# Dilated queries and keys and the merged rows' first half turned by transposing transfers, output products ordered by half

### Which function is being tuned?

```python
def hybrid_layer(x, ...):
    proj = rmsnorm(x, norm_g) @ w_in
    (a_b, a_c, a_x, a_z, c_q, c_kv, k_pe, b_z, dq, dk, dv, c_z, gate_pre) = jnp.split(proj, SPLIT_POINTS, axis=-1)
    y_a = ...                                   # short convolution, 512 features
    y_b = ... * jax.nn.silu(b_z)                # latent attention, 8 heads, 512 features
    dq = rmsnorm(dq.reshape(B, S, 3, 8, 64), dil_q_norm_g[:, None, :])
    dk = rmsnorm(dk.reshape(B, S, 3, 8, 64), dil_k_norm_g[:, None, :])
    ...                                         # per group: dilated attention of dq, dk, dv
    y_c = o_c * jax.nn.silu(c_z)                # 512 features
    g_a, g_b, g_c = jnp.split(jax.nn.sigmoid(gate_pre + b_gate), 3, axis=-1)
    merged = g_a * (y_a @ w_out_a) + g_b * (y_b @ w_out_b) + g_c * (y_c @ w_out_c)
    return x + merged @ w_o
```

### What does the change do?

The queries and keys of the dilated groups (six jobs a layer) and the first half of the merged rows (one job a layer) join the attention units' way: they are packed into planes by ScalarE, turned by a transposing transfer and joined by VectorE. `turn_dil` is gone, and `turn_merged` turns the second half alone. One set of planes serves all sixteen jobs of a layer, one after another. VectorE's join of a query writes straight into the attention's order; the keys are joined into `probs_t` first, and ScalarE then copies them with a gain that holds the gains of queries and keys both. The output products are ordered by half of the columns, all three branches of the first half before the second, with the weight tiles in the same order. The slots 6 and 7 of the ring come back into use two and four tiles later at the end of a layer.

```diff
         wins += [(4, at + 19, after + 8, at + 15), (5, at + 107, after + 88, at + 103),
-                 (6, at + 103, after + 51, at + 99), (7, at + 103, after + 56, at + 95)]
+                 (6, at + 103, after + 51, at + 101), (7, at + 103, after + 56, at + 99)]
...
+        MERGED_SWAP_AT = 107
+        DIL_SWAP_AT = (22, 32, 36, 40, 44, 48)
+        LAYER_SWAPS = {At(LAYER_AT, l, LAYER_TILES) + 52 + 15 * u // 4: unit_job(u, l)
+                       for l in range(LAYERS) for u in range(UNITS_LAYER)}
+        LAYER_SWAPS.update({At(LAYER_AT, l, LAYER_TILES) + MERGED_SWAP_AT: merged_job(l) for l in range(LAYERS)})
+        LAYER_SWAPS.update({At(LAYER_AT, l, LAYER_TILES) + at: dil_job(j, l)
+                            for l in range(LAYERS) for j, at in enumerate(DIL_SWAP_AT)})
...
-                if t in UNIT_SWAPS:
-                    sp.wait_ge(probs_packed, UNIT_SWAPS[t])
+                if t in LAYER_SWAPS:
+                    sp.wait_ge(planes_packed, LAYER_SWAPS[t])
                     sp.dma_start_transpose(swapped.rearrange("p (b s) -> p b s", s=P), planes[:, :]
-                                           ).then_inc(probs_swapped, 16)
+                                           ).then_inc(planes_swapped, 16)
...
                 def dil_evict(j):
 
-                    z = norm[:, (j + 1) % 2, :].rearrange("p (t n) -> p t n", t=TOK)
-                    if j >= 2:
-
-                        act.wait_ge(dil_turned, At(j - 1, l, 6))
                     if j == 1:
                         act.wait_ge(lora_turned, At(1, l, 1))
-                    act.activation(z, pair(fill_of(1 + j)), ACT.Copy).then_inc(act_freed, 1)
+                    if j >= 2:
+                        act.wait_ge(planes_packed, dil_job(j - 2, l))
+                    act.activation(sorted_rows(norm[:, (j + 1) % 2, :]),
+                                   pair(fill_of(1 + j)).rearrange("p t (f s) -> p t f s", s=P), ACT.Copy
+                                   ).then_inc(act_freed, 1)
+
+                def merged_pack():
+
+                    act.wait_ge(merged_ready, At(4, l, 4))
+                    act.wait_ge(planes_joined, merged_job(l) - 1)
+                    words = merged2.bitcast(U16).rearrange("p t (h f s w) -> p h w t f s", h=2, s=P, w=2)
+                    dst = planes.rearrange("p (w f t s) -> p w t f s", w=2, f=4, t=TOK)
+                    for w in range(2):
+                        ins = act.activation(dst[:, w], words[:, 0, w], ACT.Copy)
+                    ins.then_inc(planes_packed, 1)
...
-                def dil_copy(j):
-
-                    act.wait_ge(dil_turned, At(j + 1, l, 6))
-                    dst, g = (dil_q, j) if j < 3 else (dil_k, j - 3)
-                    gain = lp[:, (L_DQ, L_DK)[j // 3] + g:(L_DQ, L_DK)[j // 3] + g + 1]
-                    turned = wide(4, 1024).rearrange("p (f s) -> p f s", f=4)
-                    dst = dst[:, 4 * g:4 * g + 4, :]
-                    if j < 3:
-                        dst = dst.rearrange("p f (h r a) -> p (f h) r a", r=STRIDE, a=SUB)
...
+                def planes_pack(job, words):
+
+                    if job > 1:
+                        act.wait_ge(planes_joined, job - 1)
+                    act.activation(by_plane(planes), by_word(words.bitcast(U16)), ACT.Copy).then_inc(planes_packed, 1)
+
+                def dil_pack(j):
+
+                    act.wait_ge(dil_normed, At(j + 1, l, 6))
+                    planes_pack(dil_job(j, l), norm[:, (j + 1) % 2, :])
+
+                def key_gain(j):
+
+                    act.wait_ge(planes_joined, dil_job(j, l))
+                    g = j - DIL_GROUPS
+                    dst = dil_k[:, 4 * g:4 * g + 4, :]
+                    turned = probs_t.rearrange("p (f s) -> p f s", f=4)
+                    if g:
                         dst = dst.rearrange("p f (r a) -> p f r a", r=STRIDE)
                         turned = turned.rearrange("p f (a r) -> p f r a", r=STRIDE)
-                    act.activation(dst, turned, ACT.Copy, scale=gain).then_inc(dil_copied, 1)
+                    act.activation(dst, turned, ACT.Copy, scale=lp[:, L_DK + g:L_DK + g + 1]).then_inc(dil_copied, 1)
...
-                    if 5 <= c <= 8:
-                        dil_copy(c - 3)
+                    if 7 <= c <= 9:
+                        key_gain(c - 4)
+                    if 4 <= c <= 8:
+                        dil_pack(c - 3)
...
+                    if c == LAYER_CHUNKS + 1:
+                        merged_pack()
...
                         dil_evict(1)
-                        dil_copy(0)
+                        dil_pack(0)
...
-                act.wait_ge(merged_turned, At(3, l, 2))
-                bank_copies(x_hi, 0, wide(4, 1024), 0.5, merged_hi)
+                act.wait_ge(planes_joined, merged_job(l))
+                bank_copies(x_hi, 0, probs_t, 0.5, merged_hi)
                 refill(t + 3)
                 refill(t + 4)
-                act.wait_ge(merged_turned, At(4, l, 2))
+                act.wait_ge(merged_turned, At(3, l, 1))
...
-                step.mark(dve.tensor_scalar(lp[:, L_DQ:L_DQ + 3], lp[:, L_DQ:L_DQ + 3], HEAD ** -0.5, None, ALU.mult))
+                step.mark(dve.scalar_tensor_tensor(lp[:, L_DK:L_DK + 3], lp[:, L_DQ:L_DQ + 3], HEAD ** -0.5,
+                                                   lp[:, L_DK:L_DK + 3], ALU.mult, ALU.mult))
...
+                def merged_join():
+
+                    dve.wait_ge(planes_swapped, 16 * merged_job(l))
+                    dve.tensor_copy(by_word(probs_t.bitcast(U16)), by_plane(swapped)).then_inc(planes_joined, 1)
...
                 def probs_join(u):
 
-                    dve.wait_ge(probs_swapped, 16 * unit_count(u, l))
+                    dve.wait_ge(planes_swapped, 16 * unit_job(u, l))
                     dve.wait_ge(values_ready, At(UB + u, l, UNITS_LAYER))
-                    dve.tensor_copy(by_word(probs_t.bitcast(U16)), by_plane(swapped)).then_inc(probs_joined, 1)
+                    if u == 0:
+                        dve.wait_ge(dil_copied, At(3, l, 3))
+                    dve.tensor_copy(by_word(probs_t.bitcast(U16)), by_plane(swapped)).then_inc(planes_joined, 1)
+
+                def dil_join(j):
+
+                    dve.wait_ge(planes_swapped, 16 * dil_job(j, l))
+                    if j >= DIL_GROUPS:
+                        dve.wait_ge(values_ready, At(UB, l, UNITS_LAYER))
+                        if j > DIL_GROUPS:
+                            dve.wait_ge(dil_copied, At(j - DIL_GROUPS, l, 3))
+                        dve.tensor_copy(by_word(probs_t.bitcast(U16)), by_plane(swapped)).then_inc(planes_joined, 1)
+                        return
+                    dst = dil_q[:, 4 * j:4 * j + 4, :].rearrange("p f s -> p (f s)").bitcast(U16)
+                    dst = dst.rearrange("p (f r a h) -> p h f r a", f=8, r=STRIDE, h=2)
+                    src = swapped.rearrange("p (h f a r) -> p h f r a", h=2, f=8, r=STRIDE)
+                    for h in range(2):
+                        ins = dve.tensor_copy(dst[:, h], src[:, h])
+                    ins.then_inc(planes_joined, 1)
...
+                    if 4 <= c <= 9:
+                        dil_join(c - 4)
...
                 dve.wait_ge(weights_used, t)
-                add_product(1, 1)
+                add_product(3)
                 refill(t, 1)
+                merged_join()
                 dve.wait_ge(weights_used, t + 2)
-                add_product(2, 0)
+                add_product(4)
                 refill(t + 1)
-                bank_rests(x_lo, x_hi, 0, wide(4, 1024), 0.5, merged_hi, At(4, l, 4), merged_lo)
+                bank_rests(x_lo, x_hi, 0, probs_t, 0.5, merged_hi, At(4, l, 4), merged_lo)
                 refill(t + 2)
                 refill(t + 3)
                 dve.wait_ge(weights_used, t + 4)
-                add_product(2, 1)
+                add_product(5)
...
-                def turn_dil(j):
-
-                    pe.wait_ge(dil_normed, At(j + 1, l, 6))
-                    if j == 0:
-                        pe.wait_ge(lora_lo, At(3, l, 3))
-                    else:
-                        pe.wait_ge(dil_copied, At(j, l, 6))
-                    if j == 1:
-                        pe.wait_ge(up_copied, At(2, l, 2))
-                    z = norm[:, (j + 1) % 2, :].rearrange("p (t n) -> p t n", t=TOK)
-                    for f in range(4):
-                        for tok in range(TOK):
-                            ins = turn(wide(4, 1024)[:, f * SEQ + tok * P:f * SEQ + (tok + 1) * P],
-                                       z[:, tok, f * P:(f + 1) * P])
-                    ins.then_inc(dil_turned, 1)
...
-                        if 5 <= c <= 7 and q == 1 or c == 8 and q == 0:
-                            turn_dil(c - 3)
                         if c == 8 and q == 1:
                             pe.wait_ge(mla_ready, At(1, l, 1))
+                            pe.wait_ge(up_copied, At(2, l, 2))
```

(109 more changed lines are left out.)

8 lines of the change are left out of this document (1 added, 7 removed).

### Where does the old version spend its time?

How to read it: one execution, slowest core, us unless ns; L and a number is a source line. 1 busy time by engine, 2 the same in 40 slices (tenths; PEclk the granted TensorE clock), 3 DMA queues, 4 the chain that set the end, 5 groups by cost and what they waited for, 6 DMA issues and landing times.

```text
span 1279.4 us, 17875 instructions
## 1 busy us (share of the span) xinstructions
PE 1273.8 (100%) x7124; PEld 1080.9 (84%) x7124; DVE 903.1 (71%) x1032; ACT 764.8 (60%) x1008; POOL 87.1 (7%) x77
## 2 busy tenths in 40 slices
PE   9999999999999999999999999999999999999999
PEld 7888888987778888888888999888888889998887
DVE  6577556687978755557668578966876767688575
ACT  6676545568746566645766765654467667556441
POOL 0000000000001000000343000000012620000000
PEclk9999999999999999999999999999999999999999
DMA  9676637542476876654565666576657565558562
GB/s 343 236 286 230 216 109 250 166 126 78 142 246 206 272 224 208 205 186 147 179 201 164 198 183 196 173 224 180 199 181 230 153 217 190 158 157 231 181 197 82
DMA packets 119298, 248.03 MB, mean 194 GB/s; under 512 B 62000, under 2 KB 62128, under 8 KB 119088
## 3 DMA queue, kind: packets, MB, share of 16 engines
q1 hardware_dynamic: 116400, 238.06, 58.1%
q10 hardware_dynamic: 2816, 8.84, 2.0%
HBM read 232.19 MB, written 1.05 MB: 182 GB/s over the span
## 4 chain that ended last, share of the span: by engine, by line
PE 92%; DVE 4%; ACT 2%; DMA 1%; issue 1%; POOL 0%; SPq 0%; ACTq 0%; another core or an unknown queue 0%; POOLq 0%; DVEq 0%
PE psum L2064 23%; PE psum L2085 23%; PE psum L2065 23%; PE psum L2070 5%; PE psum L2117 5%; PE psum L2071 5%; PE psum L2132 3%; PE psum L2263 2%; DMA raw<-weights 1%; PE psum L2517 1%; DVE w_lo L1295 1%; PE psum L2363 1%; PE psum L2503 0%; ACT w_hi L678 0%; DVE y_lo L1295 0%
## 5 line engine op out<-in xcount | busy, mean ns | idle before, releaser
L1295 DVE TENSOR_TENSOR w_lo<-raw,w_hi 128x1024 fp32r<-128x1024 f32 x219 | 265.3, 1221 | 136.0 <-ACT w_hi L678 134.5
L678 ACT ACTIVATE w_hi<-raw 128x1024 fp32r<-128x1024 f32 x219 | 229.4, 1055 | 137.7 <-PE psum L2085 90.6
L2064 PE MATMUL psum<-w_hi,x_hi 128*128 128x512 f32 x552 | 217.6, 394 | 0.3 <-ACT w_hi L678 0.3
L2065 PE MATMUL psum<-w_hi,x_lo 128*128 128x512 f32 x552 | 214.7, 389 | 0.0
L1295 DVE TENSOR_TENSOR y_lo<-raw,y_hi 128x1024 fp32r<-128x1024 f32 x139 | 168.8, 1221 | 59.0 <-ACT y_hi L678 58.1
L678 ACT ACTIVATE y_hi<-raw 128x1024 fp32r<-128x1024 f32 x139 | 146.2, 1055 | 71.8 <-PE psum L2085 37.6
L2085 PE MATMUL psum<-w_lo,x_hi 128*128 128x512 f32 x552 | 170.0, 389 | 0.0
L2064 PE MATMUL psum<-y_hi,x_hi 128*128 128x512 f32 (+1 forms) x376 | 148.0, 394 | 0.0
L2065 PE MATMUL psum<-y_hi,x_lo 128*128 128x512 f32 (+1 forms) x376 | 146.3, 389 | 0.0
L2064 PEld LDWEIGHTS psum<-w_hi,x_hi 128*128 128x128 f32 x552 | 103.8, 188 | 23.6 <-issue 2.6
L2085 PEld LDWEIGHTS psum<-w_lo,x_hi 128*128 128x128 f32 x552 | 103.7, 188 | 21.7 <-DVE w_lo L1295 0.4
(11 more groups left out here) (225 smaller groups left out, 2306.4 us busy)
## 6 DMA issues: line engine op xcount, KB each, us to landing
raw<-weights SPq DMA_DIRECT2D x406, 512.0 KB, 4.3
probs<-weights SPq DMA_DIRECT2D x8, 512.0 KB, 5.3
probs_t<-weights SPq DMA_DIRECT2D x8, 512.0 KB, 5.5
arena<-gains ACTq DMA_DIRECT2D x7, 512.0 KB, 4.5
arena<-gate_bias ACTq DMA_DIRECT2D x2, 1536.0 KB, 7.7
norm<-x_feat SPq DMA_DIRECT2D x4, 256.0 KB, 5.5
res<-x SPq DMA_DIRECT2D x2, 512.0 KB, 8.3
arena<-lru_w ACTq DMA_DIRECT2D x1, 1024.0 KB, 5.2
```

What stands on the lines that cost most here:

```text
L678: act.activation(slot(t)[0], raw_place(t), ACT.Copy).then_inc(hi_ready, 1)
L1295: dve.tensor_tensor(lo, raw_place(t), hi.bitcast(F32), ALU.subtract).then_inc(lo_ready, 1)
L2064: pe.matmul(out_, l_hi, r_hi, start=start, stop=False, skip_group_check=skip)
L2065: pe.matmul(out_, l_lo, r_hi, start=False, stop=False, skip_group_check=skip)
```

### How fast was the old version?

| what | value |
| --- | --- |
| median of three runs | 1280.6 us |
| the profiled execution's own time | 1281.22 us |
| its span in the profile | 1279.4 us |
| granted TensorE clock | 1.00 of full speed in every stretch |
| TensorE (PE) busy | 1273.8 us, 100% |
| TensorE in the chain that ended last | 92% |
| VectorE (DVE) busy | 903.1 us, 71% |
| ScalarE (ACT) busy | 764.8 us, 60% |
| the load queue's share of the 16 DMA engines | 58.1% |

### What was expected?

The prediction took TensorE to bound the kernel in the hybrid layers: 1280.6 - 12.3 (transposes removed) + 1 (late refills and merged rows) = 1269.3 us. It predicted 1269.5 us, range 1266.5 to 1276.5 us.

### Did it help?

New time over old: 1.0147, so slower.

The changed kernel takes 1299.54 us (median of four runs, 1299.16 to 1299.78), against 1280.77 us before on the same chip: a ratio of 1.0147, with a 95% interval of 1.0129 to 1.0164. It is 18.8 us slower, where 11 us faster was forecast.

What follows compares the result with a forecast made beforehand.

Steps and rivals of the forecast that it cites:

- all on the path: TensorE, hybrid layers: 14 groups of eight transposes taken off, 0.88 us each, shorten the span by the full 12.3 us.
- fits on average: Same stretch: VectorE busy 26.6 and ScalarE 25.1 of 40 us, so some 12 us more each over about 60 us fits.
- The term for late refills and merged rows: Slot refills and the merged half's path (12 to 13 us against 16 us of weight tiles): 1 us taken off the saving.
- The way to the other side: One set of planes: VectorE stands until transfers land, low parts late in seven places a layer, 1 us each (14 us): 1282.3 us.

### Why was the prediction wrong?

The forecast was 1269.5 us, 11 us faster; the change made the kernel 18.8 us slower.

**The main cause.** The dilated queries and keys were turned on TensorE in a stretch at whose end TensorE needs the latent heads that VectorE has rotated, and these were ready only 0.6 us before TensorE took them. TensorE looked like the only limit, since it had no gap, but the chain that ends in VectorE's rotation was just as long (77.8 and 78.1 us from a common mark early in each layer) as TensorE's work (78.5 and 78.8 us). The change made TensorE's side 5.2 to 5.5 us shorter and VectorE's 2.3 to 3.6 us longer. TensorE then stood for 8.3 and 7.3 us, and its work behind the wait ran at half the clock: sixteen transposes took 3.30 us in place of 1.66 us. Two runs show both sides. With seven of eight of these transposes left out and nothing put in their place, the kernel took 1278.9 us against 1280.9, 2.0 us less: TensorE's busy time fell by 7.9 us, and 5.6 us came back as new waits for VectorE. With the change made but VectorE's joins of these jobs cut to an eighth, it took 1290.8 us, 8.5 us less than the change in comparison with before; the heads were ready within 0.5 us of the time before the change (77.3 and 78.6 us after the mark), and the waits for them fell from 15.6 to 9.6 us, which is what TensorE's early arrival gives.

**The step that failed first** is "all on the path": that each transpose taken off TensorE shortens the span, 12.3 us in all. The price was right (six groups a layer, 5.2 to 5.5 us, as the marks show), and they did leave TensorE. But "no gap on TensorE" says only that nothing came too late, not by how much. The question that was missing is one about the waited-for side: when was the last thing ready that TensorE needs at the end of the stretch? In the second layer VectorE ended the rotation at 1040.39 us, and TensorE began the transposes of its result at 1041.04.

**The step that failed next** is "fits on average": with VectorE busy 26.6 of 40 us, some 12 us more over 60 us would find room. The prices were right here too (joins of 1.3 to 1.5 us, packs of 1.9 us). But VectorE's free time, 20 of the 78 us, lay in waits within an ordered program, for ScalarE's high parts and squares and for GpSimd's roots, and the joins in front of the rotation found little of it: cut to an eighth, they were 4.2 us less work, and VectorE's side became 4.1 us shorter in the first layer and 1.9 us in the second, which is its old length. The page "Perfetto Trace Analysis" of the Trainium skill (Identifying the Most-Contended Engine) goes by the share of time in which an engine executes. Over the span that is 71% for VectorE in both kernels, and by that rule it wasn't the engine to look at; the traces here say that its hand-over was.

**The term for late refills and merged rows**, 1 us, was mis-sized. The prediction called the merged half's slack thin, 16 us for a path of 12 to 13 us, and then gave it almost no price. With the merged rows' transfer and the new order alone the kernel was 7.8 us slower than before: TensorE stood 2.3 us in each layer for the low part of the first half, and some 3.4 us were lost to the lower clock behind it. In the second layer of that run the way from the last add to the low part took 15.0 us, and TensorE was there after 12.8 us. The estimate had the pieces, but not the 4.7 us in which VectorE, after the join, does other work that stands first in its program. With the order alone the kernel was 3.2 us slower, by waits of 1.2 and 1.4 us for the second half.

**The lower clock** was in no term. TensorE's busy time fell 6.7 us less than the transposes that left it, and the granted clock puts 6.3 us of that down to work at the lower level.

**The way to the other side** was that VectorE stands until a transfer lands in the one set of planes, which gave 1282.3 us. It named the right place, but not the right mechanism, and was far too low. VectorE hardly stood for transfers (3.0 us in the second layer). ScalarE stood for VectorE, and TensorE for both.

**The sum** is then: merged rows and order 7.8 us (run), the dilated jobs the other 11.0 of the 18.8 us (by subtraction; they were not run alone). Reordering was tried in one place: with the rotation one chunk earlier the kernel took 1303.4 us, slower than the change, since TensorE then stood 10.1 and 10.3 us for ScalarE's copy of the heads. ScalarE's own order was left as it was. With ScalarE's packs freed from waiting for the joins it took 1307.5 us; in its trace two of GpSimd's steps a layer took 3.3 in place of 1.0 us and VectorE stood for them, so what the wait between pack and join costs is open. The run with the joins cut to an eighth bounds it: its waits for the heads, 4.2 and 5.5 us, are within 0.6 us of what TensorE's early arrival explains. That run is still some 2.5 us slower than the one with the merged half alone, though 10.6 us of TensorE's work had gone. The 9.6 us of waits for the heads and some 2.5 us more lost to the lower clock (5.7 against 3.2 us, by the granted clock) take these 10.6 us back and 1.5 us more; the last 1 us has no cause shown.

### What carries over to other kernels?

When one engine has no gaps, ask at each hand-over how long before its use the other engine's result was ready; that lead, and not the busy share, says how much can be taken off the engine before a gap opens. Ask it of the whole chain behind the result: here it ran through GpSimd, which was busy for 7% of the span and for 34 of these 78 us. Work moved from the full engine to a half-busy one must fit in front of the next hand-over, in program order, and a missed hand-over can cost twice on TensorE, since its clock can fall while it stands. Try the saving alone first: leaving the work out, with nothing in its place, showed here that 9.2 us of work were worth 2.0.

### What was not expected of the hardware?

A wait of 2.3 us was enough for the granted clock to fall, but not each time. In the run with the merged half alone it fell in both layers: after 2.25 us of waiting in the second the stretch of 4 us around the wait had 0.74 and the next 0.83. In the changed kernel two waits of 2.31 us each differ: the clock fell behind the one in the first layer and stayed at 1.00 behind the one in the second. Over the five kernels with the merged transfer it fell behind four of the eight waits of 2.25 to 2.40 us, and behind both longer ones (2.98 and 3.31 us). In the kernel with the order alone, waits of 1.25 and 1.43 us left it at 1.00. After a wait of 7.3 us the engine worked at 0.50 for at least 3 us.

A small GpSimd instruction on a 128x16 tile took 3.31 us in place of 1.03 when VectorE computed three low parts without a gap beside it. All four of these (two a layer, with ScalarE's packs freed from waiting) ended within 0.1 us of VectorE's third low part. That VectorE held it up is what the times suggest; no run tests it.
